# Four modulation slabs summed by VectorE instead of TensorE in a decoder layer on eight cores

## The chip, the cores and the metric

The kernel runs on all 8 cores of one Trainium2 chip, four cores on each of its two dies. Every core runs the same program on its own window of the sequence. The metric is the device time of the slowest core, in microseconds. Of 512 tokens a core owns 64; it computes keys and values for the whole window that ends with its own tokens, and everything behind that for its own tokens and a halo.

## What is computed

One layer of a decoder. Both of its halves are modulated by a vector `c`, and the change concerns the products of `c` with the modulation weights:

```python
def adaln(c, w, b):
    m = jax.nn.silu(c) @ w + b
    shift, scale, gate = jnp.split(m[:, None, :], 3, axis=-1)
    return shift, scale, gate

shift, scale, gate = adaln(c, mix_mod_w, mix_mod_b)
h = rmsnorm(x, mix_pre_g) * (1.0 + scale) + shift
y = token_mixing(h, w_in, ...)         # top-k attention, a state space layer (S5), gated linear attention (GLA)
x = x + gate * rmsnorm(y, mix_post_g)
shift, scale, gate = adaln(c, ffn_mod_w, ffn_mod_b)
h = rmsnorm(x, ffn_pre_g) * (1.0 + scale) + shift
y = conv_ffn(h, ffn_w_up, ffn_conv_w, ffn_conv_b, ffn_w_down)
x = x + gate * rmsnorm(y, ffn_post_g)
```

The token mixing projects h into q, k, v and an indexer for the attention, u for S5, and q, k, v, r and a low-rank gate for GLA. The attention uses, for each token, the 128 keys with the best scores of the indexer. All is float32.

## The kernel before

**Panels.** All weights are cut into panels of 128 x 2048 (1 MB). `EARLY` lists 37 panels in the order in which SyncE loads them (line 524), `EARLY_SLOTS` the place of each; 16 places (`PLACES`) of one panel exist: 0 to 3 are `ring`, 4 to 9 lie over the split h and the high parts and come free late, 10 and 11 are `r1`, 12 and 13 `r2`, 14 and 15 `r3`. Before a panel is loaded, SyncE waits until the panel before it in its place is used (`panel_free`). SyncE issues in order, so one wait holds all later loads. `LATE` is the list of the other 59 panels (gates gl0 to gl2, glu, branch, out, f7, up, down; line 539), and `FIRST_PLACES` and `MORE_PLACES` give the places that they take in turn.

**Slabs.** TensorE's program is written by hand in one order. A slab of 512 columns is two panels. k, v, gkq (GLA's k and q) and gv (GLA's v) are computed for the whole window with h and the weights both split into a high and a low part, three products for each: `channel_slab` and `token_slab`, all matmuls at line 1520. ScalarE makes the high part of a panel (`top`, line 663), VectorE or, for gkq and gv, GpSimd the low part (`low_part`, line 509), GpSimd in four pieces of 128 x 512. A slab of tokens has two halves of four token tiles, with 12 products in each. q and gr (GLA's r) are computed for own tokens alone (`tokens`).

**Folded slabs.** 24 panels hold modulation weights. Eight are multiplied at the start (`MOD_PANELS`). The other 16 are the slabs f0 to f7: f0 to f3 are the shift and scale of the second half, f4 and f5 the mixing's gate, f6 and f7 the second gate. `gemv_panel` multiplies a panel by silu(c) (`cpad`), 4 matmuls in four groups of columns of one bank; `rows_of(i, half)` calls it. ScalarE copies the bank's rows to `gemv` (`rows_copy`), and `folded(i)` on TensorE sums over the partitions with a vector of ones: for i < 4 with four products of one column each, else with one product of 512 columns. ScalarE copies the result (`folded` there) into `fmod` or `grow`.

**The order around the change.** TensorE: slab k with f1 and f2 between; `states`, `folded(2)`; slab v with the rows of f3 behind the tiles 1 and 3 of its first half, `folded(3)` behind the first tile of the second, and the rows of f4 behind tiles 1 and 3 of that; S5's output; q; `folded(4)`; the rest of S5's output; gkq with `s5_turn` between its halves (line 1641); z (the forget gate); gv with f5, `folded(5)`, and f6 in the same way; gr; `folded(6)`; then the heads' loop, i = 0 to 8, between whose parts `filler` puts GLA and the gates: gl0a, kt, gl0b, gatt, kv, gl1a, gl1b, o, gl2a, gl2b, glu, oT.

VectorE: S5's tables and state; 16 rounds of `topk` (lines 1284, 1286); the mask from them (lines 1298 to 1303, `mask_ready`); z's minimum (1310), the subtraction of the logarithm (1314), the running sums (1318, which also wait for `g_zero` from GpSimd), the chunks' last values, the tail (1326, `f_tail`); the silu of gr (1331); GLA's decayed q and k (1335 to 1337, `g_k`), for which kt on TensorE waits; then the heads.

ScalarE: high parts and copies in the order in which TensorE needs them; behind `top(gv.0)` it copies gk and gq, does z's absolute value, exponential and logarithm, and then `top(gv.1)`; behind gr the sigmoid (836) and the exponentials of the running sums (839 to 842).

`slow` is the bank in which rows and folds alternate; `SLOW` numbers its uses.

Of the kernel before, what the change touches and what calls it, by code (L numbers as in the profile page):

```python
# [78 lines left out]
def panels_of(*names):  # L79
# [6 lines left out]
         [PAN["f2"], PAN["v"], PAN["f2"] + 1, PAN["v"] + 1] + panels_of("f3", "f4", "q", "gkq") +  # L86
         [PAN["gv"], PAN["f5"], PAN["f5"] + 1, PAN["gr"] + 1, PAN["gv"] + 1, PAN["f6"], PAN["f6"] + 1, PAN["gr"]])
EARLY_SLOTS = {PAN[name] + i: s[i] for names, s in ((("f1", "f2", "f3", "f4", "f5", "f6"), (1, 2)), (("gkq",), (2, 3)),
                                                    (("q",), (0, 1)), (("k", "v", "gv"), (0, 3)), (("u",), (12, 3)),
                                                    (("f0",), (12, 13)), (("gr",), (0, 14)), (("iq",), (15,))) for name in names  # L90
# [19 lines left out]
FIRST_PLACES = (1, 2, 3, 4, 5, 6, 7, 8, 9, 0)  # L110
# [33 lines left out]
GEMV = MOD_PANELS + [PAN[f"f{i}"] + half for i in range(FOLDS) for half in range(2)]  # L144
# [9 lines left out]
SLOW = count_up([("mod", 1)] + [(f"{name}{i}", 1) for i in range(FOLDS - 1) for name in ("rows", "fold")] + [("pv", 1), ("gates", 2)] +  # L154
# [37 lines left out]
def build_program(nc):  # L192
# [19 lines left out]
    with ctx:  # L212
# [146 lines left out]
        gemv_used = sem("gemv_used")  # L359
# [49 lines left out]
        def rows_done(eng, i):  # L409
            eng.wait_ge(gemv_used, len(MOD_PANELS) + 2 * i + 2)  # L410
# [7 lines left out]
        def panel_at(p):  # L418

            region, first = next((r, f) for r, f in ((r3, 14), (r2, 12), (ring, 0)) if slot(p) >= f)  # L420
            return region[:, PW * (slot(p) - first):PW * (slot(p) - first) + PW]
# [69 lines left out]
        def panel_free(eng, p):  # L491

            first = p - p % 2 if p < PAN["iq"] else p - (p - PAN["k"]) % 2
            if p in GEMV:
                eng.wait_ge(gemv_used, GEMV.index(p) + 1)
            elif p == PAN["iq"]:
# [19 lines left out]
        def _(sp):  # L516
            for tt in range(NT):
                sp.dma_start(xtok[:, tt], x[P * tt:P * tt + P, :]).then_inc(x_in[tt], 16)
            for p in EARLY:
                if BEFORE[p] is not None:  # L520
                    panel_free(sp, BEFORE[p])
                elif p == PAN["gr"] + 1:
                    side_read(sp, SIDE["y"])
                sp.dma_start(panel_at(p), panels[p]).then_inc(panel_in[slot(p)], 16)
# [134 lines left out]
        def _(act):  # L659
# [137 lines left out]
            rows_copy(3)  # L797
            act.wait_ge(score_mul, HI)
            for tt in range(NT):
                acc_copy(ACC["v"] + tt, v_sb[:, tt])  # L800
                if tt == 0:
                    folded(3)
            rows_copy(4)
# [3 lines left out]
            folded(4)  # L807
# [21 lines left out]
            rows_copy(5)  # L829
            for tt in range(NT):  # L830
                acc_copy(ACC["gv"] + tt, gv[:, tt], scale=vcol[:, tt:tt + 1])
                if tt == 0:
                    folded(5)
            rows_copy(6)
            acc_read(act, ACC["gr"])
            act.activation(sr, acc(ACC["gr"])[:, :], ACT.Sigmoid).then_inc(r_sig, 1)
            folded(6)
# [1352 lines left out]
```

## Time and profile before

| | us |
|---|---|
| runs of the kernel | 415.12, 412.69, 415.0; median 415.0 |
| the profiled execution | 414.14 |
| its span on core 7, the slowest | 412.4 |
| spans of the cores 0 to 7 | 408.7, 406.4, 407.1, 408.4, 408.2, 409.7, 411.0, 412.4 |

The time of the profiled execution is 1.7 us longer than its span: what lies outside the program's instructions. Times in the trace count from the first instruction of the core that is shown, core 7 where nothing else is said. A busy time is a union, so overlapping records count once; the mean of a group is that of one record. A float32 matmul leaves two records in the trace.

### The profile page before, as it was taken

The numbers are of one execution on the slowest core, as the hardware profiler recorded it, in microseconds if no ns is written. First come the engines' busy times: TensorE is split into PE (matmuls) and PEld (weight loads), VectorE is DVE, ScalarE is ACT, GpSimd is POOL, SyncE is SP. The second block draws the span as 40 slices with busy tenths as digits, with TensorE's granted clock in tenths as the row PEclk, the third lists the DMA queues.
The fourth block names the chain that finished last, engine by engine and source line by source line (L and its number), as shares of the span: only waits on it lengthen the run. The fifth ranks groups of instructions, "written<-read, shape, count | busy, mean of one in ns | idle before, by whom it ended". The sixth has DMA issues, their size and how long they took to land.

```text
span 412.4 us, 6880 instructions; the slowest of 8 cores (406.4 to 412.4 us)
## 1 busy us (share of the span) xinstructions
PE 390.6 (95%) x2754; PEld 221.5 (54%) x2754; DVE 212.6 (52%) x568; ACT 156.7 (38%) x293; POOL 64.8 (16%) x94
## 2 busy tenths in 40 slices
PE   1899999999999999999999999999999999999994
PEld 1665676677676766866634544555345333344531
DVE  2589399999999999924003301032222403333731
ACT  4733244622340124371345544253122215433630
POOL 1000245003007016829000000000500000000000
PEclk9998999999999999999999996999999999999998
DMA  7999994209995967536699999999999999999901
GB/s 232 325 343 344 334 334 168 104 15 165 229 307 141 311 260 222 203 126 235 203 346 302 333 348 350 335 319 313 322 350 343 318 327 341 342 346 339 311 23 25
DMA packets 21600, 109.67 MB, mean 266 GB/s; under 512 B 2336, under 2 KB 2480, under 8 KB 13888
## 3 DMA queue, kind: packets, MB, share of 16 engines
q1 hardware_dynamic: 19168, 103.03, 74.2%
q0 software_dynamic: 2256, 6.05, 7.1%
q8 instruction: 22, 0.36, 0.5%
q10 hardware_dynamic: 144, 0.15, 0.1%
q14 instruction: 10, 0.08, 0.1%
HBM read 106.47 MB, written 1.57 MB: 262 GB/s over the span
## 4 chain that ended last, share of the span: by engine, by line
PE 71%; DVE 19%; issue 3%; ACT 3%; DMA 2%; SPq 0%; DVEq 0%; ACTq 0%
PE bank L1520 67%; DMA r<-x 2%; DVE work L1189 1%; DVE r_tmp L1008 1%; PE bank L2087 1%; DVE r_tmp L1011 1%; DVE r_tmp L1010 1%; DVE r_tmp L1009 1%; DVE r_tmp L1158 1%; PE bank L1648 1%; DVE r L1163 1%; DVE r_kv L1131 1%; ACT r_tmp L913 1%; DVE h_lo_r L1144 1%; DVE r_tmp L1161 1%
## 5 line engine op out<-in xcount | busy, mean ns | idle before, releaser
L1495 DVE SCALAR_TENSOR_TENSOR r_tmp<-r_u,cols_sb,r_tmp 128x64 f32<-128x64 f32 x88 | 20.8, 281 | 28.7 <-ACT r_tmp L976 27.2
L1520 PE MATMUL bank<-h_hi_r,highs_r 128*128 128x512 f32 x80 | 33.0, 412 | 1.5 <-ACT h_hi_r L663 1.5
L1520 PE MATMUL bank<-h_lo_r,highs_r 128*128 128x512 f32 x80 | 32.1, 401 | 0.2
L1520 PE MATMUL bank<-r,r_kv 128*32 128x256 f32 (+2 forms) x256 | 31.1, 449 | 0.6 <-ACT r_kv L663 0.6
L1520 PE MATMUL bank<-ring,r_s 128*32 128x256 f32 (+2 forms) x192 | 30.9, 474 | 0.0
L1520 PE MATMUL bank<-highs_r,h_hi_r 128*128 128x512 f32 (+1 forms) x72 | 28.5, 395 | 0.1
L1520 PE MATMUL bank<-highs_r,h_lo_r 128*128 128x512 f32 (+1 forms) x72 | 27.3, 379 | 0.0
L1520 PE MATMUL bank<-ring_r,h_hi_r 128*128 128x512 f32 (+1 forms) x72 | 27.2, 378 | 0.0
L1520 PE MATMUL bank<-h_hi_r,ring_r 128*128 128x512 f32 x64 | 25.1, 392 | 0.2 <-DVE ring_r L1141 0.2
L509 POOL TENSOR_TENSOR ring_r<-ring,highs_r 128x512 fp32r<-128x512 f32 x16 | 21.0, 1346 | 21.5 <-ACT highs_r L663 21.5
L663 ACT ACTIVATE r_ph<-bank 128x512 f32<-128x512 f32 (+2 forms) x21 | 10.8, 520 | 31.0 <-PE bank L1520 28.4
L1520 PEld LDWEIGHTS bank<-r,r_kv 128*32 128x32 f32 (+2 forms) x256 | 13.2, 123 | 17.4 <-issue 13.6
L1520 PE MATMUL bank<-r_kv,r_ph 128*128 128x64 f32 (+2 forms) x96 | 21.9, 387 | 0.4 <-ACT r_ph L663 0.4
L663 ACT ACTIVATE highs_r<-ring 128x2048 fp32r<-128x2048 f32 (+1 forms) x12 | 17.8, 1481 | 9.7 <-DMA ring<-panels 9.7
L1520 PEld LDWEIGHTS bank<-ring,r_s 128*32 128x32 f32 (+2 forms) x192 | 11.7, 129 | 18.2 <-issue 16.2
L1520 PE MATMUL bank<-ring,cpad 128*32 128x512 f32 x152 | 20.0, 604 | 1.4 <-DMA ring<-panels 1.1
L1403 DVE CUSTOM_DVE_ANT_0 r_tmp<-bank,mb 128x512 f32<-128x512 f32 x8 | 5.4, 687 | 29.3 <-PE bank L1520 29.3
L1520 PEld LDWEIGHTS bank<-h_hi_r,highs_r 128*128 128x128 f32 x80 | 15.2, 190 | 9.7 <-issue 6.9
L663 ACT ACTIVATE gemv<-bank 128x512 f32<-128x512 f32 x12 | 7.2, 597 | 34.8 <-PE bank L1520 28.7
L1520 PE MATMUL bank<-ring,r_kv 128*32 128x256 f32 (+1 forms) x168 | 19.9, 455 | 0.0
L663 ACT ACTIVATE r_kv<-bank 128x512 f32<-128x512 f32 (+1 forms) x16 | 9.2, 581 | 25.7 <-PE bank L1520 24.8
L1520 PEld LDWEIGHTS bank<-highs_r,h_hi_r 128*128 128x128 f32 x72 | 13.5, 188 | 8.3 <-issue 5.1
(358 smaller groups left out, 729.8 us busy)
## 6 DMA issues: line engine op xcount, KB each, us to landing
ring<-panels SPq DMA_DIRECT2D x48, 1024.0 KB, 12.5
r<-panels SPq DMA_DIRECT2D x24, 1024.0 KB, 20.0
h_hi<-panels SPq DMA_DIRECT2D x8, 1024.0 KB, 20.2
h_lo<-panels SPq DMA_DIRECT2D x8, 1024.0 KB, 19.2
highs<-panels SPq DMA_DIRECT2D x8, 1024.0 KB, 20.7
r<-x SPq DMA_DIRECT2D x4, 512.0 KB, 7.7
u_dram<-r_u POOLq DMA_DIRECT2D x1, 1024.0 KB, 5.2
r_u<-u_dram POOLq DMA_DIRECT2D x8, 128.0 KB, 10.2
```

The source lines that it names most:

```text
L509: eng.tensor_tensor(low_at(p)[:, cut], panel_at(p)[:, cut], high_at(p)[:, cut].bitcast(F32), ALU.subtract).then_inc(signal, 1)
L663: act.activation(dst, src, ACT.Copy, scale=scale).then_inc(signal, 1)
L913: act.activation((junk, junk_h)[i], src, ACT.Square, accum_out=stat[:, first + i:first + i + 1]).then_inc(y_sq, 1)
L1008: st.do(tt_(t[0], ar, br, ALU.mult))
L1009: st.do(tt_(t[1], ai, bi, ALU.mult))
L1010: st.do(tt_(t[2], ar, bi, ALU.mult))
L1011: st.do(tt_(t[3], ai, br, ALU.mult))
L1131: ts(hT[:, k], hT[:, k], pre[:, k:k + 1], mod[:, k:k + 1], ALU.mult, ALU.add).then_inc(h_whole, 1)
L1144: tt_(h_lo[:, k0 + k], hT[:, k0 + k], h_hi[:, k0 + k].bitcast(F32), ALU.subtract).then_inc(h_split, 1)
L1403: dve.tensor_tensor_reduce(logit[:, i % 2], side(n)[:, :], mb, -(DH ** -0.5), 3.0e38, ALU.add, ALU.min, amax[:, i:i + 1]).then_inc(side_ou ...
L1495: stt(cb[:, j % 2, r, q], uT[:, j % 2, r, q, 2 - back:2 - back + OWN], col("conv_w", (2 - back) * 2 * NF + ch), cb[:, j % 2, r, q], ALU.mu ...
L1520: ins = pe.matmul(dst, w, moving, start=start, stop=stop, **kw)
```

## The change

The slabs f3 to f6 (`BY_VECTOR`) are multiplied by VectorE. `row_sums_of(i)` accumulates the eight products of a 128 x 512 block of weights with silu(c)'s column, in one of two buffers in `r_ph`, each instruction waiting for the one before; `vector_used` counts the panels used. TensorE's `folded(i)` waits for both panels of slab i and takes the row sums in place of `gemv`. ScalarE's `rows_copy` of 3 to 6 is gone. VectorE does slabs 3 and 4 between the mask and z, 5 and 6 between the tail and the silu of gr.

On TensorE the rows of f3 to f6 are gone; `folded(3)` stands behind the first tile of gv's first half, `folded(4)` behind the first tile of its second half, `folded(5)` behind gr, and `folded(6)` in the heads' loop at i = 0 behind kt. In `filler`, gl2a stands ahead of o.

The loads between k and gr have another order and other places: q and gkq ahead of f3 and f4; f3 in `r1` (places 10 and 11, once S5's state is done); gkq and gv in places 0 and 3; f5 and f6 in places 14 and 1; gr in places 0 and 2. The late panels take the places 3 to 9, 0, 2, 1 first.

```diff
-         [PAN["f2"], PAN["v"], PAN["f2"] + 1, PAN["v"] + 1] + panels_of("f3", "f4", "q", "gkq") +
-         [PAN["gv"], PAN["f5"], PAN["f5"] + 1, PAN["gr"] + 1, PAN["gv"] + 1, PAN["f6"], PAN["f6"] + 1, PAN["gr"]])
-EARLY_SLOTS = {PAN[name] + i: s[i] for names, s in ((("f1", "f2", "f3", "f4", "f5", "f6"), (1, 2)), (("gkq",), (2, 3)),
-                                                    (("q",), (0, 1)), (("k", "v", "gv"), (0, 3)), (("u",), (12, 3)),
-                                                    (("f0",), (12, 13)), (("gr",), (0, 14)), (("iq",), (15,))) for name in names
+         [PAN["f2"], PAN["v"], PAN["f2"] + 1, PAN["v"] + 1] + panels_of("q", "gkq", "f3", "f4") +
+         [PAN["f5"], PAN["gv"], PAN["gv"] + 1, PAN["f5"] + 1, PAN["gr"] + 1, PAN["gr"], PAN["f6"], PAN["f6"] + 1])
+EARLY_SLOTS = {PAN[name] + i: s[i] for names, s in ((("f1", "f2", "q", "f4"), (1, 2)), (("f3",), (10, 11)),
+                                                    (("k", "v", "gkq", "gv"), (0, 3)), (("u",), (12, 3)),
+                                                    (("f5", "f6"), (14, 1)),
+                                                    (("f0",), (12, 13)), (("gr",), (0, 2)), (("iq",), (15,))) for name in names
...
-FIRST_PLACES = (1, 2, 3, 4, 5, 6, 7, 8, 9, 0)
+FIRST_PLACES = (3, 4, 5, 6, 7, 8, 9, 0, 2, 1)
...
-GEMV = MOD_PANELS + [PAN[f"f{i}"] + half for i in range(FOLDS) for half in range(2)]
+BY_VECTOR = (3, 4, 5, 6)
+VECTOR_PANELS = [PAN[f"f{i}"] + half for i in BY_VECTOR for half in range(2)]
+GEMV = MOD_PANELS + [PAN[f"f{i}"] + half for i in range(FOLDS) if i not in BY_VECTOR for half in range(2)]
...
+        def row_sums(i):
+            return r_ph[:, BW * ((i + 1) % 2):BW * ((i + 1) % 2) + BW]
...
             if p in GEMV:
                 eng.wait_ge(gemv_used, GEMV.index(p) + 1)
+            elif p in VECTOR_PANELS:
+                eng.wait_ge(vector_used, VECTOR_PANELS.index(p) + 1)
...
-                elif p == PAN["gr"] + 1:
+                elif p == PAN["f5"]:
                     side_read(sp, SIDE["y"])
+                elif p in (PAN["f3"], PAN["f3"] + 1):
+                    sp.wait_ge(state_ready, 2)
...
             folded(2)
-            rows_copy(3)
             act.wait_ge(score_mul, HI)
             for tt in range(NT):
                 acc_copy(ACC["v"] + tt, v_sb[:, tt])
-                if tt == 0:
-                    folded(3)
-            rows_copy(4)
             top(PAN["gkq"])
             act.wait_ge(toep_in, 16 * L)
             acc_copy(ACC["q"], qtok[:, :])
-            folded(4)
...
             act.wait_ge(valid_here, 48)
-            rows_copy(5)
+            folded(3)
+            act.wait_ge(vector_used, 1)
             for tt in range(NT):
                 acc_copy(ACC["gv"] + tt, gv[:, tt], scale=vcol[:, tt:tt + 1])
                 if tt == 0:
-                    folded(5)
-            rows_copy(6)
+                    folded(4)
             acc_read(act, ACC["gr"])
             act.activation(sr, acc(ACC["gr"])[:, :], ACT.Sigmoid).then_inc(r_sig, 1)
-            folded(6)
+            folded(5)
...
             act.activation(e3, tail, ACT.Exp, scale=1.0 / TAU).then_inc(g_dec, 1)
+            folded(6)
...
+            def row_sums_of(i):
+
+                if i == BY_VECTOR[0]:
+                    side_read(dve, SIDE["y"])
+                elif i >= BY_VECTOR[0] + 2:
+                    fold_done(dve, i - 2)
+                for half in range(2):
+                    p = PAN[f"f{i}"] + half
+                    panel_here(dve, p)
+                    for g in range(4):
+                        w, c = panel(p, BW)[:, g], cpad[:, 4 * half + g, 0:1]
+                        if half == g == 0:
+                            st.do(ts(row_sums(i), w, c, None, ALU.mult))
+                        else:
+                            ins = stt(row_sums(i), w, c, row_sums(i), ALU.mult, ALU.add)
+                            if g < 3:
+                                st.do(ins)
+                            else:
+                                ins.then_inc(vector_used, 1)
+                        if g < 3:
+                            st.settle()
+                        elif not half:
+                            dve.wait_ge(vector_used, VECTOR_PANELS.index(p) + 1)
+
+            row_sums_of(3)
+            row_sums_of(4)
...
                 cum.rearrange("p a (c t) -> p (a c) t", t=GC), ALU.subtract).then_inc(f_tail, 1)
+            row_sums_of(5)
+            row_sums_of(6)
...
-                slow_copied(pe, SLOW[f"rows{i}"])
+                slow_copied(pe, SLOW[f"fold{i}"] - 1)
+                row = gemv[:, 0]
+                if i in BY_VECTOR:
+                    pe.wait_ge(vector_used, VECTOR_PANELS.index(PAN[f"f{i}"]) + 2)
+                    row = row_sums(i)
...
             def in_v(half, tt):
-                if tt == 0:
-                    if half:
-                        folded(3)
-                    else:
-                        states(1)
-                elif tt % 2:
-                    rows_of(3 + half, tt // 2)
+                if tt == half == 0:
+                    states(1)
...
             def in_gv(half, tt):
-                if tt == 0 and half:
-                    folded(5)
-                elif tt % 2:
-                    rows_of(5 + half, tt // 2)
+                if tt == 0:
+                    folded(3 + half)
 
             token_slab("gv", in_gv)
             tokens(ACC["gr"], PAN["gr"], h_own, NK, BW, every, True)
-            folded(6)
+            folded(5)
...
-                      4: ("o", "gl2a"), 5: ("gl2b",), 6: ("glu",), 7: ("oT",)}
+                      4: ("gl2a", "o"), 5: ("gl2b",), 6: ("glu",), 7: ("oT",)}
...
                 for part in filler.get(i, ()):
                     gla(part)
+                if i == 0:
+                    folded(6)
```

## Rows read from the trace of the kernel before

**Rows 1.** The page's first line: the span and those of all cores.
```profile
span 412.4 us, 6880 instructions; the slowest of 8 cores (406.4 to 412.4 us)
```
**Rows 2.** The page's busy times, and tenths in 40 slices of 10.3 us.
```profile
PE 390.6 (95%) x2754; PEld 221.5 (54%) x2754; DVE 212.6 (52%) x568; ACT 156.7 (38%) x293; POOL 64.8 (16%) x94
...
DVE  2589399999999999924003301032222403333731
...
DMA  7999994209995967536699999999999999999901
```
**Rows 3.** The page's chain that ended last: shares of the span by engine.
```profile
PE 71%; DVE 19%; issue 3%; ACT 3%; DMA 2%; SPq 0%; DVEq 0%; ACTq 0%
```
**Rows 4.** TensorE's groups by form, 120 to 245 us; busy us, mean ns, idle before.
```profile
L1520 PE MATMUL bank<-ring,cpad 128*32 128x512 f32 x64 | 8.5, 605 | 0.0
...
L1520 PE MATMUL bank<-gemv,ones 128*1 128x512 f32 x6 | 3.1, 590 | 0.0
...
L1520 PE MATMUL bank<-ones,gemv 128*128 128x1 f32 x8 | 0.9, 239 | 0.0
```
**Rows 5.** TensorE's timeline, four places: start us, us, instruction.
```profile
167.34 0.49 PE L1641 MATMUL bank<-ident,r_tmp 128*128 128x128 f32 x3
...
176.86 0.48 PE L1520 MATMUL bank<-highs_r,h_hi_r 128*128 128x512 f32 x1
...
179.71 0.39 PE L1520 MATMUL bank<-highs_r,h_hi_r 128*128 128x512 f32 x1
...
404.72 1.89 PE L1520 MATMUL bank<-ring,r_u 128*64 128x512 f32 x8
```
**Rows 6.** VectorE's groups by form, 90 to 125 us: the indexer's scores.
```profile
L1189 DVE SCALAR_TENSOR_TENSOR work<-r_kv,iw,work 128x512 f32<-128x512 f32 x6 | 4.5, 750 | 0.3
...
L1191 DVE TENSOR_SCALAR work<-r_kv,iw 128x512 f32<-128x512 f32 x1 | 0.5, 505 | 0.0
```
**Rows 7.** VectorE's timeline, 170 to 196 us: the mask, z, the tail.
```profile
170.57 1.52 DVE L1299 TENSOR_SCALAR mb<-mb 128x512 f32<-128x512 f32 x1
172.13 1.66 DVE L1301 TENSOR_TENSOR mb<-mb,work 128x512 f32<-128x512 f32 x1
173.82 1.40 DVE L1303 TENSOR_SCALAR mb<-mb 128x512 f32<-128x512 f32 x1
176.71 1.61 DVE L1310 TENSOR_SCALAR r<-bank,cols_sb 128x512 f32<-128x512 f32 x2 [1.49 <-ACT r L821]
...
194.16 1.23 DVE L1326 TENSOR_TENSOR r<-stat,r 128x1024 f32<-128x1024 f32 x1
```
**Rows 8.** GpSimd's timeline, the low parts of gv's two panels.
```profile
170.45 5.88 POOL L509 TENSOR_TENSOR ring_r<-ring,highs_r 128x512 fp32r<-128x512 f32 x4 [1.68 <-ACT highs_r L663]
184.36 5.03 POOL L509 TENSOR_TENSOR ring_r<-ring,highs_r 128x512 fp32r<-128x512 f32 x4 [8.02 <-ACT highs_r L663]
```
**Rows 9.** SyncE's loads: landing times, 150 to 200 us; the first late load's issue.
```profile
DMA to landing us min/median/max: 4.8/6.2/8.2
...
198.16 0.39 SPq L539 DMA_DIRECT2D ring<-panels  x1
```
**Rows 10.** Core 6: VectorE's mask, and TensorE's first product of gv.
```profile
171.59 0.42 DVE L1299 TENSOR_SCALAR mb<-mb 128x512 f32<-128x512 f32 x1
172.04 0.69 DVE L1301 TENSOR_TENSOR mb<-mb,work 128x512 f32<-128x512 f32 x1
172.77 1.40 DVE L1303 TENSOR_SCALAR mb<-mb 128x512 f32<-128x512 f32 x1
...
178.59 0.48 PE L1520 MATMUL bank<-highs_r,h_hi_r 128*128 128x512 f32 x1
```
**Rows 11.** Core 4: a gap and the stretch behind it; then core 7, 249 us.
```profile
114.86 1.05 PE L1520 MATMUL bank<-ones,gemv 128*128 128x1 f32 x8 [1.31 <-ACT gemv L663]
...
115.90:119.30 3.40, 3.34 (x9) 2.68 (x9) 3.16 (x5) 1.47 (x1) 0.00 (x0) 0.50 1.03 320
...
248.90:255.70 6.80, 6.80 (x26) 2.83 (x24) 0.86 (x2) 3.79 (x8) 0.00 (x0) 0.50 0.99 342
```
**Rows 12.** Stretch view: us, busy PE, PEld, DVE, ACT, POOL, clock, DMA share, GB/s.
```profile
220.00:240.00 20.00, 20.00 (x171) 9.58 (x171) 4.11 (x15) 9.74 (x17) 0.00 (x0) 1.00 0.98 331
```

More of the change, by code:

```diff
@@ L153 @@
                  ("y", 1), ("yT", 1), ("z", 2), ("att", 2 * HA), ("norm", 2), ("upT", 2 * (PAIRS + 1)), ("last", 1)])
-SLOW = count_up([("mod", 1)] + [(f"{name}{i}", 1) for i in range(FOLDS - 1) for name in ("rows", "fold")] + [("pv", 1), ("gates", 2)] +
+SLOW = count_up([("mod", 1)] + [(f"{name}{i}", 1) for i in range(FOLDS - 1) for name in ("rows", "fold")
+                                if name == "fold" or i not in BY_VECTOR] + [("pv", 1), ("gates", 2)] +
                 [("rows7", 1), ("fold7", 1), ("gate_ffn", 1)])
@@ L358, in build_program @@
         mod_rows, mod_cols = sem("mod_rows"), sem("mod_cols")
-        gemv_used = sem("gemv_used")
+        gemv_used, vector_used = sem("gemv_used"), sem("vector_used")
         mod_ready, fmod_ready, grow_ready = sem("mod_ready"), sem("fmod_ready"), sem("grow_ready")
@@ L409, in rows_done @@
         def rows_done(eng, i):
[L410 removed]
+            eng.wait_ge(gemv_used, GEMV.index(PAN[f"f{i}"] + 1) + 1)
+        def row_sums(i):
+            return r_ph[:, BW * ((i + 1) % 2):BW * ((i + 1) % 2) + BW]
         def fold_done(eng, i):
@@ L418, in panel_at @@
         def panel_at(p):
-            region, first = next((r, f) for r, f in ((r3, 14), (r2, 12), (ring, 0)) if slot(p) >= f)
+            region, first = next((r, f) for r, f in ((r3, 14), (r2, 12), (r1, 10), (ring, 0)) if slot(p) >= f)
             return region[:, PW * (slot(p) - first):PW * (slot(p) - first) + PW]
@@ L1676, in folded @@
             def folded(i):
-                slow_copied(pe, SLOW[f"rows{i}"])
+                slow_copied(pe, SLOW[f"fold{i}"] - 1)
[3 more added lines that the diff above has]
+                    row = row_sums(i)
                 if i < 4:
-                    gemv_columns(gemv[:, 0], slow, 0, slow_done)
+                    gemv_columns(row, slow, 0, slow_done)
                 else:
-                    mm(slow[32 * (i - 4):32 * (i - 4) + 1, :], ones[:, 0:1], gemv[:, 0], True, True, slow_done)
+                    mm(slow[32 * (i - 4):32 * (i - 4) + 1, :], ones[:, 0:1], row, True, True, slow_done)
             def dots(h):
@@ L1860, in _ @@
             tokens(ACC["q"], PAN["q"], h_own, NK, BW, every, True)
-            folded(4)
             s5_output((2, 3))
```

## Prediction

> **What bounds the kernel now.** I read the cores first: they differ by 6 us, core 7 is last and sets the time [rows 1]. Then the head of the page: TensorE is busy 95% of the span, while VectorE is full until about 175 us and mostly empty behind that; the DMA engines have a hole between 60 and 100 us and half-empty slices around 180 us, and are full from 206 to 390 us [rows 2]. The chain that ended last is 71% TensorE and 19% VectorE [rows 3]. So what TensorE no longer does is time saved, if nothing that it waits for comes later. The change moves work from TensorE to VectorE just where VectorE stops being full, so the question is read in the stretch of 118 to 212 us, from the slab v to the end of gr, on the timelines of the engines.
>
> The profiled execution took 414.1 us, 1.7 more than its span, and lies 0.2% under the median of the three runs, 415.0. About 1% is what a measurement of this kernel can tell from no change. The sum is made on core 7 against 414.1.
>
> **What goes from TensorE.** The folded slabs 3 to 6 are eight panels; their 64 matmul records keep TensorE busy for 8.5 us, and the overlap with their neighbours taken off it is 1.0 us a panel, so 8.0 us [rows 4]. All folds stay: fold 3 is 0.9 us for its eight records, each of folds 4 to 6 is 3.1 / 3 = 1.0 us [rows 4]. They only move: 3 from v to gv, 4 from behind q to gv, 5 behind gr, 6 into the heads. ScalarE loses four copies of the rows, off its path. Before the gv slab begins TensorE is therefore relieved of four panels (4.0), fold 3 (0.8) and fold 4 (0.86): it could come there 5.66 us earlier, at 171.2 instead of 176.9 us [rows 5].
>
> **What VectorE gets, and who waits.** A slab is one TENSOR_SCALAR and seven SCALAR_TENSOR_TENSOR of 128x512. The same shapes took 505 and 751 ns [rows 6]; with 0.04 us between chained instructions a slab is 0.5 + 7 x 0.75 + 8 x 0.04 = 6.1 us. Slabs 3 and 4 stand behind the mask, whose last instruction ends at 173.82 + 1.40 = 175.2 us [rows 7]. Nothing in the rounds ahead of it depends on what TensorE drops, so VectorE doesn't come earlier. Slab 3 is then done at 181.3 us at best.
>
> TensorE asks for it in program order: `folded(3)` stands behind the first token tile of the gv slab. That tile is 12 products, and took from 176.86 to 179.7 us [rows 5]; 5.66 us earlier its end is 174.1 us. From there TensorE, with all of gv, gr and the heads queued behind the wait, stands until slab 3 is summed: 7.2 us at least. The 5.66 us won ahead of it are gone, and 1.5 us of the rest with them.
>
> I look next for what makes slab 3 later still. GpSimd computes the low parts of the gv panels in four pieces each, at 170.45 and 184.36 us [rows 8]. The first is held by the new place of gv.0: its load now waits until the first half of gkq has been used (the turn of y behind it stood at 167.3, so 161.7 us now [rows 5]), takes 4.8 us to land as the fastest loads here do [rows 9], and 1.9 us of ScalarE for the high part, so it starts at about 169 and not 5.66 us earlier; TensorE would wait some 2 us for its pieces, inside the longer wait for slab 3. The second hangs on ScalarE's queue behind z, moves with TensorE, and comes at 184.36 - 5.66 = 178.7 us, in the middle of slab 3. Beside GpSimd's pieces VectorE is slowed: on core 7 the mask's TENSOR_SCALAR took 1.52 and its TENSOR_TENSOR 1.66 us [rows 7], on core 6, where the piece had not begun, 0.42 and 0.69 us [rows 10], so 0.97 us more for each instruction of two inputs. No row has a SCALAR_TENSOR_TENSOR of two tensors beside GpSimd; its bounds are 0.75 and 0.75 + 0.97 = 1.72 us. I take the upper one, from the TENSOR_TENSOR, which is nearest in what it reads. By 178.7 us the first of slab 3's second half is under way, three remain: 3 x 0.97 = 2.9 us. Slab 3 ends at 181.3 + 2.9 = 184.2 us.
>
> The Trainium skill (SBUF — State Buffer, section on SBUF's two separate sides) says that VectorE and GpSimd share a port pair under an exclusive lock, held for a whole instruction, and that a VectorE instruction with two SBUF inputs takes part in it against a GpSimd one that reads SBUF. By that rule the accumulating instructions block, and slab 3 ends at 184.2 us; were it not so, at 181.3 us.
>
> The sum on core 7: before, the second tile of gv began at 179.7 us. Now it begins after slab 3, 0.1 us of signalling and fold 3 (0.8): 184.2 + 0.9 = 185.1 us, 5.4 us late. Behind it the other four panels are gone (-4.0), fold 4 stands for fold 5 (nothing), and fold 5 for fold 6 behind gr; fold 6 follows among the heads and is the extra 0.95 us. Net 5.4 - 4.0 + 0.95 = +2.3 us. Without the contention it is -0.6 us. With one piece more meeting slab 3 and 0.5 us more in the mask it is +3.8 us.
>
> **The clock.** TensorE's granted clock falls from the upper to the lower level after idleness: on core 4 a gap of 1.31 us at 114.9 us was followed by 3.4 us at 0.50, with the 512-column products half as fast [rows 11]. A wait of 7 to 10 us should do no less. One such stretch on busy work costs 3.4 / 2 = 1.7 us; core 7 has one of 6.8 us already, at 249 us, so two, 3.4 us, is the upper end; none is the lower, if it falls inside the wait. I take one. Then 414.1 + 2.3 + 1.7 = 418.1 us.
>
> **The rest of the change costs nothing by this reading.** z, the running sums and the tail run on VectorE behind slab 4. Their twelve instructions, from L1310 to L1326, are 7.6 us of work; the first two and the last stand in the rows [rows 7], slab 4 is 6.1 and one more contended, so the tail ends near 199 instead of 195.4 us; it is read by ScalarE only after gr, about 213 us. Slab 5 follows until 205, before `folded(5)` needs it. The places 14 and 1 make f6.0 and f6.1 wait for slab 5's halves, so slab 6 ends near 213 us, before fold 6, and before ScalarE has the exponentials that kt waits for, which hang on gr as they did. On SyncE's queue all gate panels are behind f6.1, which waits for VectorE until about 205 us; the first gate panel was issued at 198 us before [rows 9]. It lands near 213 us, as TensorE is ready for it. From there the stream of panels is some 6 to 7 us later than it was. At 331 GB/s a panel is 3.2 us [rows 12], the full slices of the DMA engines end at 392 us and the last panel was used at 404.7 us [rows 2, 5]: about 10 us of slack cover it. With that cover gone each microsecond of the stream would cost one. "gl2a" ahead of "o" only frees two panels 4 us earlier, in a stretch with no wait for a load; "o" has no reader on TensorE before "oT". Nothing.
>
> **Rivals.**
> The wait is hidden and the 8 us are kept. For it: VectorE is half idle from 180 us on [rows 2]. Against it: the rounds and the mask end at 175.2 us whatever TensorE does. It would take 414.1 - 8.0 = 406.1 us.
> The wait is there but bare: no contention, no slower clock. 414.1 - 0.6 = 413.5 us. On core 6 the mask ended at 174.2 us, 4.4 us ahead of gv against 1.7 on core 7 [rows 5, 7, 10], so there 3 us would be gained; if core 7 loses its slow stretch of 6.8 us too, 410 us. For it: the overlap with GpSimd hangs on half a microsecond.
> It is worse than forecast: slab 3 meets all four pieces and the mask is later (+3.8), and TensorE's lower level is held for two stretches (+3.4): 421.3 us. It decides if the pieces for gv.1 begin before 178 us.
> The loads decide: gl0 is later than TensorE's first need. Here gl0.0 is due at 213 to 215 us; each panel more ahead of it costs 3.2 us on top, 421.3 us again. For it: SyncE's queue now stands behind VectorE. Against it: four gate panels are issued within 3 us once it is free.
>
> **How the numbers follow.** The forecast 0.62, its own range 415.5 to 421; hidden 0.07; bare 0.19; worse by clock, contention or loads 0.12. Faster by over 1% (below 410.9): the hidden case and a quarter of the bare one, 0.12. Slower by over 1% (above 419.2): the worse case and a third of the forecast's range, 0.32. Within 1%: 0.56. The range 409.5 to 422 leaves out the hidden case and the far tail.
>
> **What would show it.** Eight records of SCALAR_TENSOR_TENSOR and TENSOR_SCALAR for slab 3 right behind the mask's last; a gap of TensorE of 7 to 10 us, ended by VectorE, behind the first 12 products of gv; instructions of slab 3 at 1.7 us beside GpSimd's pieces; a granted clock of 0.5 behind the gap; gr ending at about 213 us on core 7; gaps for ring panels at gl0 under 1 us. It is wrong if that gap is under 4 us, if instructions beside GpSimd stay at 0.75 us, or if TensorE waits for loads by more than 2 us in all behind gr.

## The result, and the profile after

The changed kernel took 420.9 us (median of 4 runs, three of them between 418.5 and 420.9); the kernel before, run beside it, 415.1 us. The ratio of the two is 1.015, with a 95% interval of 1.011 to 1.020: slower by 4.5 to 8 us. The forecast was 418.1 us, the range 409.5 to 422. The profiled execution took 420.9 us. In the fourth run, 464.8 us, the cores of one die had a lower clock than the others, and such runs are left out of every ratio here.

The page's first line, the busy times, three of the rows of slices and the chain, to be laid beside [rows 1 to 3]:

```profile
span 418.9 us, 6785 instructions; the slowest of 8 cores (410.6 to 418.9 us)
...
PE 383.0 (91%) x2690; PEld 222.4 (53%) x2690; DVE 243.8 (58%) x600; ACT 154.2 (37%) x289; POOL 65.4 (16%) x94
...
DVE  1689499999999999999953121023322402334631
...
PEclk9998999999989999977999999999999999999998
DMA  8999995229684398506799999999999999999971
...
PE 55%; DVE 32%; DMA 5%; issue 4%; ACT 3%; SPq 0%; DVEq 0%; ACTq 0%
```

TensorE is busy 7.6 us less, and the span is 6.5 us longer. VectorE is now full until about 210 us, not 175. The chain has lost 16 points of TensorE and gained 13 of VectorE: the end is set by waits. `PEclk` falls to 7 in two slices, 178 to 199 us. The slowest core is now 5. Its waits, and one of core 3, from TensorE's timeline (core 5 first; the bracket is the idle time and what ended it):

```profile
147.34 0.64 PE L1555 MATMUL bank<-r,r_tmp 128*32 128x128 f32 x16 [3.69 <-POOL r_tmp L630]
...
179.01 0.50 PE L1555 MATMUL bank<-highs_r,h_hi_r 128*128 128x512 f32 x1 [0.72 <-POOL ring_r L518]
...
187.94 1.84 PE L1555 MATMUL bank<-ones,r_ph 128*128 128x1 f32 x8 [7.96 <-DVE r_ph L1326]
...
224.18 1.94 PE L1555 MATMUL bank<-h_hi,r_s 128*64 128x512 f32 x8 [1.54 <-DMA h_hi<-panels]
```

```profile
217.44 3.12 PE L1555 MATMUL bank<-ring,r_s 128*64 128x512 f32 x8 [2.57 <-DVE r_u L1366]
```

There are five kinds of wait, of which the sum of the prediction has one. In the order of time: the first products of S5's output wait for GpSimd's copy of `r_tmp`, which stands behind VectorE's state (3.7 to 4.5 us, all cores). The pieces of gv's low part (0.2 to 0.7 us each). Fold 3 waits for slab 3: 7.96 us on core 5, 8.09 on core 1, 1.24 on core 2, none on the other five. And gl0's first product waits for a bank that VectorE frees with the silu of gr (line 1366), which now stands behind slab 6: 2.0 to 3.7 us on cores 2, 3, 4, 6 and 7. The load of gl0.1 comes last: 0.4 to 1.5 us on cores 0, 1, 4, 5 and 6.

VectorE's timeline on core 5, which answers to [rows 6, 7]:

```profile
173.17 1.55 DVE L1305 TENSOR_TENSOR work<-work,mb 128x512 f32<-128x512 f32 x1
174.64 1.50 DVE L1306 TENSOR_SCALAR mb<-mb 128x512 f32<-128x512 f32 x1
176.17 1.66 DVE L1308 TENSOR_TENSOR mb<-mb,work 128x512 f32<-128x512 f32 x1
177.86 1.38 DVE L1310 TENSOR_SCALAR mb<-mb 128x512 f32<-128x512 f32 x1
179.17 0.47 DVE L1324 TENSOR_SCALAR r_ph<-r,cpad 128x512 f32<-128x512 f32 x1
179.68 8.12 DVE L1326 SCALAR_TENSOR_TENSOR r_ph<-r,cpad,r_ph 128x512 f32<-128x512 f32 x7
187.72 2.40 DVE L1324 TENSOR_SCALAR r_ph<-ring,cpad 128x512 f32<-128x512 f32 x1
190.16 5.48 DVE L1326 SCALAR_TENSOR_TENSOR r_ph<-ring,cpad,r_ph 128x512 f32<-128x512 f32 x7
...
213.39 0.49 DVE L1324 TENSOR_SCALAR r_ph<-r,cpad 128x512 f32<-128x512 f32 x1 [4.07 <-DMA r<-panels]
...
219.75 0.68 DVE L1366 TENSOR_TENSOR r_u<-r_u,bank 128x512 f32<-128x512 f32 x1
```

Alone the seven accumulating instructions take 5.48 us (slab 4, the last row but two); in slab 3 they take 8.12. One by one, those of slab 3 take 0.75 us, or 1.63 beside a piece of GpSimd's. All four instructions of the mask are stretched too, so it ends at 179.2 us. Slab 6 begins 4.07 us late, because f6.0 is not there, and the silu is the very next instruction behind it.

VectorE was held up even ahead of the mask. Four short instructions between the rounds met the pieces of gkq's second panel on GpSimd; core 5 after, and the same four on core 7 before:

```profile
163.07 4.00 DVE L1300 TENSOR_SCALAR r_u<-r_u,cols_sb 128x128 f32<-128x128 f32 x4
...
161.91 5.07 POOL L518 TENSOR_TENSOR ring_r<-ring,highs_r 128x512 fp32r<-128x512 f32 x4 [10.08 <-ACT highs_r L674]
```

```profile
162.99 0.87 DVE L1293 TENSOR_SCALAR r_u<-r_u,cols_sb 128x128 f32<-128x128 f32 x4
```

In the changed kernel three of the four are stretched on cores 1 and 5 alone, the two with the wait of 8 us. On core 5 the loss is 3.1 us here, 3.9 in the mask and 2.65 in slab 3. Without these 9.7 us slab 3 would have ended at 178.1 us (an estimate from these rows), ahead of TensorE at 180.0. By this estimate the contention with GpSimd makes the whole of this wait.

SyncE's issues on core 5 show why slab 6 is late, and answer to [rows 9]:

```profile
192.51 7.69 SPq L535 DMA_DIRECT2D ring<-panels  x3
206.19 0.33 SPq L535 DMA_DIRECT2D r<-panels  x1
209.34 0.33 SPq L535 DMA_DIRECT2D ring<-panels  x1
211.93 0.39 SPq L550 DMA_DIRECT2D ring<-panels  x1
```

The first group is f5.1 and gr.1, which wait for slab 4's halves, and gr.0, which waits for gv.0; 206.19 and 209.34 are f6.0 and f6.1, behind slab 5's halves; 211.93 is gl0.0, issued at 198.16 before. Its new place, 3, is that of gv.1, so here it waited for TensorE to finish gv; so it did on cores 0, 1, 3, 5 and 7, while on 2, 4 and 6 it went out right behind f6.1. It landed at 220.3 us, against 204.5 before, 8.4 us after its issue against 6.3.

The windows of core 3 give the clock (us, busy PE, PEld, DVE, ACT, POOL, granted clock, DMA share, GB/s), as in [rows 11]:

```profile
146.40:149.80 3.40, 3.33 (x64) 3.21 (x64) 3.26 (x8) 0.00 (x0) 3.40 (x4) 0.50 0.99 299
177.10:187.30 10.20, 9.87 (x25) 6.99 (x26) 9.95 (x9) 6.52 (x7) 7.31 (x6) 0.50 0.14 57
218.10:221.50 3.40, 3.40 (x10) 0.73 (x8) 3.11 (x7) 0.00 (x0) 0.00 (x0) 0.50 1.01 306
```

Each stretch at 0.50 (1.2 of 2.4 GHz) stands behind one of the waits. The long one is on cores 0, 1, 3, 5 and 7; on core 3 it is nearly all busy, so it alone costs 9.87 / 2 = 4.9 us. That core has no wait for fold 3, and ends only 3.2 us ahead of core 5: the two prices are alternatives.

The account, core 5 after against core 7 before. TensorE's timeline, first product of gv and turn of kt (core 5 after), and that turn on core 7 before:

```profile
175.12 0.48 PE L1555 MATMUL bank<-highs_r,h_hi_r 128*128 128x512 f32 x1
...
227.91 1.09 PE L1940 MATMUL bank<-ident,r 128*128 128x128 f32 x8
```

```profile
219.22 1.09 PE L1909 MATMUL bank<-ident,r 128*128 128x128 f32 x8
```

The gv slab begins at 175.1 us, not 176.9 [rows 5]: 1.7 us won. The turn of kt begins at 227.9, not 219.2: 8.7 us lost. Between the two, the four panels that are gone give 4.0 back. Against them stand the pieces of gv's low part, 0.46 + 0.72 = 1.2; the wait for slab 3, 8.0; half clock on 5.36 us of busy work behind it, 2.7; one fold more, 0.95; and the load of gl0.1, 1.5. That is 14.35 - 4.0 = 10.35, and 8.7 + 1.7 = 10.4 was measured. Behind kt, fold 6 adds 1.0, and core 7's stretch of 6.8 us at half clock [rows 11] is absent, 3.4 us: 8.7 + 1.0 - 3.4 = 6.3 of the 6.5 us.

### The profile page after: what moved, and what is told of

The parts are those of the page before. It is cut to its first block, busy times and chain, and to the rows that moved or that the text cites. A ratio compares the mean times of both kernels' runs of the same rounds, so it can differ in the third digit from the quotient of the medians.

```text
span 418.9 us, 6785 instructions; the slowest of 8 cores (410.6 to 418.9 us)
## 1 busy us (share of the span) xinstructions
PE 383.0 (91%) x2690; PEld 222.4 (53%) x2690; DVE 243.8 (58%) x600; ACT 154.2 (37%) x289; POOL 65.4 (16%) x94
## 4 chain that ended last, share of the span: by engine, by line
PE 55%; DVE 32%; DMA 5%; issue 4%; ACT 3%; SPq 0%; DVEq 0%; ACTq 0%
PE bank L1555 51%; DVE work L1293 3%; DMA h_hi<-panels 3%; DVE stat L1291 3%; DVE r_ph L1326 2%; DMA r<-x 2%; DVE r_tmp L1015 1%; DVE r_tmp L1016 1%; DVE r_tmp L1018 1%; DVE r_tmp L1017 1%; PE bank L2120 1%; DVE r L1272 1%; PE bank L1755 1%; DVE r_u L1300 1%; DVE r_tmp L1165 1%
## 5 line engine op out<-in xcount | busy, mean ns | idle before, releaser
L1555 PE MATMUL bank<-ring,r_s 128*32 128x256 f32 (+2 forms) x224 | 37.1, 474 | 0.0
L1555 PE MATMUL bank<-highs_r,h_hi_r 128*128 128x512 f32 (+1 forms) x72 | 29.4, 408 | 1.2 <-POOL ring_r L518 1.2
L1555 PE MATMUL bank<-highs_r,h_lo_r 128*128 128x512 f32 (+1 forms) x72 | 28.5, 396 | 0.0
L1555 PE MATMUL bank<-ring_r,h_hi_r 128*128 128x512 f32 (+1 forms) x72 | 28.5, 396 | 0.0
L518 POOL TENSOR_TENSOR ring_r<-ring,highs_r 128x512 fp32r<-128x512 f32 x16 | 22.4, 1428 | 19.7 <-ACT highs_r L674 19.7
L1555 PEld LDWEIGHTS bank<-ring,r_s 128*32 128x32 f32 (+2 forms) x224 | 14.0, 129 | 21.5 <-issue 17.8
L1555 PEld LDWEIGHTS bank<-highs_r,h_hi_r 128*128 128x128 f32 x72 | 14.5, 201 | 6.0 <-POOL ring_r L518 2.3
L1555 PEld LDWEIGHTS bank<-h_lo_r,highs_r 128*128 128x128 f32 x80 | 15.4, 192 | 4.2 <-DVE h_lo_r L1151 0.8
L1555 PEld LDWEIGHTS bank<-r_kv,r_ph 128*128 128x128 f32 (+2 forms) x96 | 12.8, 189 | 7.6 <-issue 5.9
L1555 PEld LDWEIGHTS bank<-ring_r,h_hi_r 128*128 128x128 f32 x72 | 14.4, 200 | 2.6
```

The lines of the kernel that those rows point to most:

```text
L518: eng.tensor_tensor(low_at(p)[:, cut], panel_at(p)[:, cut], high_at(p)[:, cut].bitcast(F32), ALU.subtract).then_inc(signal, 1)
L1555: ins = pe.matmul(dst, w, moving, start=start, stop=stop, **kw)
```

## The experiments

Each ratio is to the kernel before on the same chip, with its 95% interval behind it.

**b_less34.** The kernel before, with 32 of 512 columns in the products of f3 and f4, so that most of those two slabs is left out.

```diff
-                mm(dst[...], cpad[:, 4 * half + g], w[:, g], ...)
+                cols_ = 32 if p in panels_of("f3", "f4") else BW
+                mm(dst[..., 0:cols_], cpad[:, 4 * half + g], w[:, g, 0:cols_], ...)
```

> The kernel before, with the products of f3 and f4 cut to 32 of 512 columns (most of their sums are left out). Theory A: these rows stood in front of a wait that is there anyway, for GpSimd's copy of u_pair behind VectorE's state, so TensorE comes to S5's output 4 us earlier and stands there for 3 to 4 us; the time falls by 0 to 1 us (ratio 0.997 to 1.002), and GpSimd's copy ends a gap of about 3.5 us near 147 us. Rival: the rows are worth their 4 us, ratio 0.990, no such gap.

1.002 (1.000 to 1.004): nothing, though the four panels are about 0.8 us shorter each. Core 3, TensorE's timeline:

```profile
148.77 0.65 PE L1520 MATMUL bank<-r,r_tmp 128*32 128x128 f32 x16 [1.25 <-POOL r_tmp L619]
```

So most of the panels of f3 and f4 lay beside VectorE's state: what TensorE drops there, it waits. The kernel before, core 7, GpSimd's copy and TensorE's first product that reads it:

```profile
146.02 0.81 POOL L619 COPY r_tmp<-r_u 128x256 f32<-128x256 f32 x2
...
148.30 0.62 PE L1520 MATMUL bank<-r,r_tmp 128*32 128x128 f32 x16
```

There the copy ended at 146.8 us, 1.5 us before its use. The folds stayed in this run, and 0.2 us of each panel, so the gap is 1.2 to 2.0 us, not the 3 to 4 expected, nor the 3.7 or more of the changed kernel. Some 1 us does arrive at gv (the table below), and is spent later: seven of the eight cores have a stretch of 6.8 us at half clock at about 247 us, in the profile of before one.

**b_less56.** The same edit for f5 and f6.

> The kernel before, with the products of f5 and f6 cut to 32 of 512 columns (most of their sums are left out). All theories: nothing of VectorE or GpSimd is waited for between z and gr, so the 4 us are won, ratio 0.989 to 0.992, gr ends 4 us earlier. If the sum of panels is wrong, less. It is the other half of the ledger of the eight panels.

0.994 (0.9915 to 0.997): 2.4 us gained of some 3.2. These panels are on the path. The stretch at 245 us is there on three cores; b_fill and v56_fill explain it.

**a_zero_low.** The changed kernel, with GpSimd's subtractions for gv's low parts replaced by memsets; the low part of gv's weights is left out.

```diff
+                if p in panels_of("gv"):
+                    eng.memset(low_at(p)[:, cut].bitcast(F32), 0.0).then_inc(signal, 1)
+                    continue
                 eng.tensor_tensor(low_at(p)[:, cut], panel_at(p)[:, cut], ...)
```

> The changed kernel, with GpSimd's subtractions for gv's low parts replaced by memsets to zero (the low part of gv's weights is left out). Theory A, the port: beside a GpSimd instruction with SBUF inputs VectorE's row sums take 1.2 to 1.8 us instead of 0.75; beside a memset they don't. Then each of the 28 accumulating instructions is 0.76 to 0.8 us, slab 3 is done 2 to 4 us earlier, the gap in front of fold 3 shrinks by as much where there is one, z and slabs 5 and 6 come 6 us earlier, and the time falls by 3 to 6 us (ratio to before 1.000 to 1.008). Rival: the accumulating form is slow by itself or by the panel's place; it stays at 1.1 to 1.2 us in slabs 3 and 4 and the time stays at 1.015.

1.001 (0.999 to 1.004), so 5.7 us less than the changed kernel. Slab 3 on core 3, first with the memsets, then in the changed kernel:

```profile
171.84 5.47 DVE L1329 SCALAR_TENSOR_TENSOR r_ph<-r,cpad,r_ph 128x512 f32<-128x512 f32 x7
```

```profile
172.85 9.16 DVE L1326 SCALAR_TENSOR_TENSOR r_ph<-r,cpad,r_ph 128x512 f32<-128x512 f32 x7
```

3.7 us a slab, for slabs 3 and 4 alike: each slab met four pieces. GpSimd's four memsets there:

```profile
172.39 1.92 POOL L519 MEMSET ring_r<- 128x512 f32 x4 [5.63 <-ACT highs_r L677]
```

They write the same bytes, but read nothing and are shorter (1.92 us for four; the subtractions took 6.32). All 28 accumulating instructions are back at 0.75 us, also those beside a memset. The wait for fold 3 is 3.5 us on core 0, 1.6 on core 7 and none elsewhere: on these two cores the four instructions between the rounds met gkq's pieces, which still subtract (4.0 us for 0.9), as they did on cores 0 and 1 of a_six_late below, with waits of 7.1 and 2.1 us. The stretches of 10.2 us at half clock are gone. So are TensorE's gaps for gv's pieces, on all cores. The 5.7 us are therefore the contention, these gaps and the slower clock behind either, together. On core 5 the contention is the larger part, by the estimate above; on core 3, where the long stretch stood behind a gap for a piece, this run doesn't part them.

**v56.** The kernel before, with slabs 5 and 6 alone by VectorE, 5 behind the mask and 6 behind the tail, and the old places and loads.

```diff
+BY_VECTOR = (5, 6)
...
             ts(mb, mb, -1.0, BIG, ALU.add, ALU.mult).then_inc(mask_ready, 1)
+            row_sums_of(5)
...
             tt_(tail..., ALU.subtract).then_inc(f_tail, 1)
+            row_sums_of(6)
```

> The kernel before, with slabs 5 and 6 alone summed by VectorE (5 behind the mask, 6 behind the tail); 3 and 4, the loads, the places and the order of the heads as before. Theory A: slabs 3 and 4 are what cost: their rows were covered on TensorE, and on VectorE they delay everything behind the mask. Then this keeps the 4 us of b_less56: ratio 0.988 to 0.994, slab 5 done by 182 us and slab 6 by 202 us, no wait of TensorE for either. Rival: any row sums on VectorE in this stretch come back as waits (fold 5, or the silu of gr in front of gl0): ratio 0.998 to 1.01, with a gap ended by VectorE.

0.993 (0.991 to 0.9955), 2.9 us under the kernel before and 9 under the changed one. No gap of TensorE is ended by VectorE; slab 6 ends at 199 to 203 us and the silu of gr at 206 to 210. The same arithmetic on the same engine is a gain here, with half as much of it, asked for late, and with the old loads; no run parts these three. How far each kernel is, on core 3, from its timelines (in brackets: from the end of GpSimd's copy, which VectorE's start sets and the edits don't):

| kernel | copy ends | gv begins | heads begin |
|---|---|---|---|
| before | 145.8 | 176.0 (30.2) | 211.8 (66.0) |
| b_less34 | 148.3 | 177.4 (29.1) | 213.2 (64.9) |
| b_less56 | 146.5 | 177.3 (30.8) | 210.0 (63.5) |
| changed | 146.0 | 175.9 (29.9) | 213.7 (67.7) |
| v56 | 146.5 | 176.9 (30.4) | 207.9 (61.4) |

v56 has all of its 4 us and more at the heads; the ratio shows 2.9.

**a_fold_late, a_six_late, a_both.** The first moves folds 3 and 4 down, the second moves slab 6 behind the silu, and the third does both.

```diff
             def in_gv(half, tt):
-                if tt == 0:
-                    folded(3 + half)
+                if tt == 0 and half:
+                    folded(3)
             token_slab("gv", in_gv)
+            folded(4)
```

> The changed kernel with fold 3 behind the first tile of gv's second half and fold 4 behind the whole of gv, so that TensorE reaches fold 3 some 4 us of products later. Theory A (three waits, each of which takes what the one ahead of it gives back): the wait of 8 us for slab 3 on cores 1 and 5 shrinks to 1 to 4 us, but VectorE's queue (slabs 5 and 6, then silu of gr) ends when it did, so the gap ahead of gl0 ended by VectorE's silu multiply grows by 1 to 3 us there; the ratio to the kernel before is 1.009 to 1.014, against 1.015 for the whole change. Theory B (the wait for fold 3 is the one loss that counts): the whole 8 us of core 5 come back less what gr then meets, ratio 0.998 to 1.003. Theory C (the lower clock decides, the waits only happen to stand beside it): no gain, 1.015, with the stretches at 0.5 where they were.

```diff
             row_sums_of(5)
-            row_sums_of(6)
...
+                if i == 1:
+                    row_sums_of(6)
```

> The changed kernel with slab 6 no longer ahead of silu of gr on VectorE: it is summed among the heads' rows and folded on TensorE two heads later. Theory A: the gap ahead of gl0 that VectorE's silu multiply ends (2.0 to 3.7 us on cores 2, 3, 4, 6, 7) goes, the gap for fold 3 on cores 1 and 5 stays at about 8 us; since core 5 is the last core and has no such gap, the ratio falls little, 1.010 to 1.014. Theory B (only the wait for fold 3 counts): 1.015, unchanged. Theory C (the clock decides): 1.015, unchanged.

> The changed kernel with both edits: folds 3 and 4 later, slab 6 among the heads. Theory A (the waits are in series, and one alone only hands its time on): both gaps gone or under 1.5 us, the ratio 1.000 to 1.006, lower than the sum of the two single edits would give; what is left over the expected gain is the contention with GpSimd and the wait for the turned y that GpSimd copies. Theory B (fold 3 alone): the same as with folds late alone. Theory C (the clock): 1.012 to 1.015.

Measured: 1.015 (1.010 to 1.020), 1.016 (1.012 to 1.021) and 1.018 (1.015 to 1.021). Neither wait, nor both together, gives anything back; theory A, that they hand time to each other and that taking both away pays, fell. The timelines say what took their place: TensorE's first product of gl0, in this order on core 3 of a_fold_late, core 7 of a_six_late and core 0 of a_both:

```profile
219.63 3.68 PE L1555 MATMUL bank<-ring,r_s 128*64 128x512 f32 x8 [6.53 <-DVE r_u L1366]
```

```profile
218.58 3.42 PE L1559 MATMUL bank<-ring,r_s 128*64 128x512 f32 x8 [6.32 <-DMA ring<-panels]
```

```profile
212.34 1.13 PE L1559 MATMUL bank<-r_kv,r_ph 64*128 64x512 f32 x4
218.94 3.68 PE L1559 MATMUL bank<-ring,r_s 128*64 128x512 f32 x8 [5.47 <-DMA ring<-panels]
```

In all three TensorE is there at 212 to 213.5 us and starts at about 219. With the silu out of the way (in a_both VectorE had done it at 212.8 us) the releaser is the load of gl0.0, which landed at 218.9. It is the last link of SyncE's chain: slab 5's halves, f6.0, f6.1, gl0.0. It was issued at 204.9 and took 14.0 us to land, with f6.0 and f6.1 ahead of it and eight more panels issued before it landed. The first product took 3.4 to 3.7 us for 1.9 of work: half clock again. Theory C, that only the clock decides, isn't excluded by these three.

**a_three.** a_both, and the two panels of f6 loaded behind the four of gl0.

```diff
-            for p in EARLY:
+            for p in EARLY[:-2]:
                 early(p)
             for n, load in enumerate(LATE):
+                if n == 4:
+                    early(PAN["f6"])
+                    early(PAN["f6"] + 1)
```

> The changed kernel with folds 3 and 4 later, slab 6 among the heads, and the two panels of slab 6 loaded behind the four of gl0 instead of ahead of them. Theory D (formed after the three runs in which one or two waits were taken away and nothing came back: ahead of gl0 two chains end within 1 us of each other, VectorE's queue to silu of gr and the load of gl0.0, which stands behind slab 5 and the two panels of f6; whichever is taken away, the other holds TensorE to about 219 us): with all three edits gl0.0 lands before TensorE needs it at 213 us, the gap of 4.4 to 6.1 us goes, and the ratio falls from 1.018 to 1.002 to 1.008. Theory C (the lower clock decides, the gaps don't): 1.013 to 1.018, as before. Rival E (slab 6 now comes late for its fold, or the queue of loads loses at its end what it gains here): 1.010 to 1.016, with a gap ended by VectorE's sums or by loads further on.

1.006 (1.002 to 1.010), from 1.018: theory D holds, and theory C, which expected 1.013 or more, falls. Core 0, the same two groups, without a gap and at full speed:

```profile
209.55 1.13 PE L1565 MATMUL bank<-r_kv,r_ph 64*128 64x512 f32 x4
210.61 1.94 PE L1565 MATMUL bank<-ring,r_s 128*64 128x512 f32 x8
```

What is left on the last core, 3, is the wait behind the state (3.7), two pieces of gv (1.3) and one load (2.0).

**a_three_zero.** a_three with the memsets of a_zero_low, and what that leaves out.

> The three edits and, besides, GpSimd's subtractions for the low parts of gv's panels replaced by memsets of zero, which leaves out the low part of gv's weights. Theory D: the contention that stretches slabs 3 and 4 is covered once the folds stand later, so this is worth only the gaps for the low parts themselves (about 2 us): 0.996 to 1.002. Rival (contention still sets the end of slab 5, and by it the loads): 4 us or more below the kernel with the three edits alone, 0.990 to 0.995.

0.996 (0.993 to 0.999): another 0.010, or 4 us, on an interval that makes it 2 to 6. Theory D had priced it at 0.996 to 1.002, the rival at 0.995 or less; the middle lies between them, so how much of it is the gaps for the pieces and how much the earlier slabs stays open. Even with the folds and loads moved and gv's low part left out, eight panels less on TensorE give 1.7 us.

**b_fill.** The kernel before, with `("gl2a", "o")` for `("o", "gl2a")` at i = 4.

> The kernel before with one part of the change alone: gl2a ahead of the GLA output among the heads. My prediction priced it at nothing. Theory A: ratio 0.998 to 1.002, and no new gap of TensorE behind the heads. Rival: the GLA output has a reader that it now reaches later (the norm of o, then oT), and a gap of 1 to 3 us appears ahead of oT; ratio 1.003 to 1.007.

0.998 (0.9965 to 1.000), as priced. But at the place where core 7 of before ran at half clock [rows 11] this kernel shows, on core 7 and the seven others alike:

```profile
248.90:255.70 6.80, 6.80 (x64) 3.25 (x60) 0.00 (x0) 0.66 (x2) 0.00 (x0) 1.00 1.00 336
```

**v56_fill.** v56 and that swap.

> The kernel before with slabs 5 and 6 alone by VectorE, and gl2a ahead of the GLA output. The first alone was 0.993, the second alone 0.998 within its interval of nothing. If they are independent: 0.990 to 0.994; if the second only fills a wait that the first has not got: 0.993.

The first ratio was 0.985 with an interval of 0.977 to 0.992, too wide to part 0.985 from 0.991. The same kernel in more executions:

> The kernel before with slabs 5 and 6 alone by VectorE and gl2a ahead of the GLA output, timed again in more rounds, since its first ratio, 0.985, has a wide interval. If the two parts are independent: 0.990 to 0.994, the first ratio being low by chance. If they help each other: 0.983 to 0.988 again.

0.986 (0.984 to 0.989): 408.3 against 413.8 us, below v56's interval, the fastest kernel here. Independent parts would give 0.993 x 0.998 = 0.991, so they help each other, though not by much more than the noise. The page of v56 has the stretch of 6.8 us at half clock at about 245 us on cores 1, 2, 4, 6 and 7; v56_fill_again has it on none. Core 7 of v56, TensorE's timeline and the window:

```profile
243.58 1.12 PE L1551 MATMUL bank<-r_kv,r_ph 64*128 64x512 f32 x2 [0.44 <-ACT r_ph L671]
244.63 0.49 PE L1551 MATMUL bank<-r 128*128 128x128 f32 x2
...
245.89 0.69 PE L1551 MATMUL bank<-r,r_s 64*64 64x128 f32 x4
...
249.21 3.57 PE L1551 MATMUL bank<-highs,r_s 128*64 128x512 f32 x8
```

```profile
238.00:245.60 7.60, 7.16 (x61) 3.91 (x60) 1.66 (x6) 5.86 (x11) 0.55 (x1) 1.00 1.02 342
245.70:252.50 6.80, 6.80 (x26) 2.90 (x27) 0.85 (x2) 3.79 (x8) 0.00 (x0) 0.50 0.98 319
```

Core 3 of v56_fill_again, where gl2a's wide products follow the gap instead:

```profile
243.79 1.94 PE L1551 MATMUL bank<-highs,r_s 128*64 128x512 f32 x8
```

With "o" next, narrow products follow the narrow ones of the heads and the gap of 0.44 us, and the clock falls on some cores: on five here, on seven in b_less34, but on one in the kernel before, whose order and gap are the same. With gl2a next it falls on none of eight cores in b_fill, v56_fill_again and the changed kernel. So in these profiles it came only with "o" next; what decides on which cores no row shows. The price is 6.8 / 2 = 3.4 us on the cores that have it, and the ratios differ by 0.007, 2.8 us.

## Why the prediction was right, and where it was wrong

**The sum came out 2.8 us low, inside the range, but not by its own terms.** The direction and the cause (VectorE late, GpSimd beside it, a slower clock behind the wait) were right; three steps missed. Against the sum, slab 3 was done 3.6 us later, the clock cost 1.0 more and the load of gl0.1 1.5; core 7's own stretch of 3.4 us was gone, for which the prediction had no reason. That this offset brought the time so near is luck.

**The relief ahead of gv: wrong.** "It could come there 5.66 us earlier, at 171.2" was 0.5 us on core 7 (176.3) and 1.7 on core 5; on core 3, where the clock fell behind the wait, 0.3 (the table). The step took all four panels and two folds as path. The row that speaks against it was in the trace: GpSimd's copy for S5 ended at 146.8 us, 1.5 us before TensorE used it. So of the 4.8 us ahead of the copy no more than 1.5 could be won, and with fold 4, which stands behind it, 2.4. The wait for slab 3 was forecast on core 7 and came on cores 1 and 5 (1.2 us on core 2), since TensorE reached fold 3 not at 174.1 but at about 180.

**When slab 3 is done: right in mechanism, low in size.** The forecast was 184.2 us; it was 187.8 on core 5. Alone an instruction took 0.752 us and a slab 5.95 to 6.0 (6.1 forecast). On cores 1 and 5 the order was the one forecast: gv.0's pieces in the mask, gv.1's in slab 3's second half. "Three remain: 3 x 0.97 = 2.9 us" measured 2.65 there, three instructions at 1.63 us for a forecast of 1.72. But the mask lost 3.9 us, not the 3.0 of core 7 before, the instructions between the rounds 3.1 where core 7 lost nothing, and the first of slab 4 another 1.9. "The rounds and the mask end at 175.2 us whatever TensorE does" left out that the change also moves GpSimd's pieces, and these reach into the rounds: the mask ended at 179.2. On cores 0, 2, 3 and 7 the mask was free, gv.0's pieces met slab 3 and gv.1's slab 4, and each lost 3.6 to 3.7. The rule of the Trainium skill (SBUF — State Buffer, the section on the two sides), which says that one of the pair blocks for the other's whole instruction, is borne out in kind: 9.16 us for seven beside GpSimd's subtractions, 5.47 beside its memsets, so on core 3 slab 3 takes 3.7 us less in a_zero_low.

**The wait for fold 3 on the core that is last: right.** 7.2 to 10 us were named, 7.96 measured, behind the first 12 products of gv.

**The clock: right in kind, too small.** "I take one" stretch of 3.4 us, 1.7 us. Core 5 had one of 10.2 us, of which 5.4 were busy, 2.7 us; cores 0, 3 and 7, without that wait, had it on busy work, at 4.8 to 5.0. On six cores a further stretch follows the wait behind the state.

**"The rest of the change costs nothing": wrong.** It holds for z, the tail, slab 5 and the late stream of loads, whose slack did cover 6 to 7 us (the last panels cost 0.5 us on core 2, nothing elsewhere). It fails for the silu of gr, which the prediction did not place at all: it is the instruction behind slab 6, and gl0 needs its bank. And it fails for gl0.0: "It lands near 213 us" was 212.8 to 220.3. The issue of f6.1, behind slab 5, was forecast for about 205 us and came at 202.1 to 209.3. Two things were not in the step: that gl0.0 in gv.1's place waits for the end of gv, so that on core 5 what delays TensorE delays this load (issued at 211.9); and that, with f6.0 and f6.1 ahead of it and the next panels behind, it is 8.0 to 10.9 us from issue to landing, 5.9 to 7.0 before. The rival "the loads decide" named the right queue; core 5 hid it, since TensorE was as late as the load (220.7 against 220.3). On core 5 three chains end at gl0 within half a microsecond (the load at 220.3, the silu at 220.4, TensorE's own products at 220.8), on cores 2, 3, 4, 6 and 7 the load and the silu within 0.8: that is why moving one or two of them gave back nothing, and moving all three gave 5 us against a_both.

**The swap of gl2a and o: time right, reading wrong.** It was called nothing because no wait stood there. It removes a fall of the clock, 3.4 us on each core that has it. In the change it did its share unseen: no core of the changed kernel has the stretch at 249 us. "Bare" had allowed for the loss of core 7's stretch, but for no reason.

Left open: what each of GpSimd's pieces costs once the folds stand late, and what the new order and places of the loads cost, which were not run by themselves. And whether S5's output could begin earlier with VectorE's state ahead of other work wasn't tried.

## What to carry to other kernels

Work taken off the bounding engine is worth nothing up to the next wait that the work had covered: before pricing it, look at each operand's ready time behind the cut, not only at waits that the profile already shows. Where a gain is missing and a wait is visible, find every chain that ends at that place; removing one of three level chains looks like proof that it did not matter. Look, too, at what the helper engine runs beside: a third engine's work that moves by a microsecond can land on it. And a helper engine gets the work that is asked for late: two slabs gave 3 us, four lost 6.

## What the runs showed of the hardware

VectorE beside GpSimd's reading subtractions of 128x512: a SCALAR_TENSOR_TENSOR of 128x512 went from 0.75 to between 1.63 and 1.85 us, a TENSOR_SCALAR of 128x128 from 0.28 to 1.3, and one of 128x512 from 0.48 to 2.40 on two cores. GpSimd's four subtractions took 6.0 to 6.9 us there, 5.0 to 5.2 elsewhere. Beside its memsets of 128x512 every SCALAR_TENSOR_TENSOR stayed at 0.75; a few TENSOR_SCALARs of 0.42 to 0.48 us took 0.58 to 0.82.

TensorE's granted clock fell with TensorE almost wholly busy. On core 3 it was 0.50 for 10.2 us with 9.87 busy; ahead of it stood narrow products (16 partitions, then 128x128), the first products of gv and a gap of 0.54 us. In the heads a gap of 0.44 us between narrow products was followed by a fall on five of eight cores of v56 and on one of the kernel before, and with wide products behind the same gap on none. The Trainium skill (TensorE: Matmul & The Clock Gate, Part 1) has the lower clock as the default that activity lifts. The trace agrees on core 5, where the clock fell within the wait of 7.96 us; on core 3 the clock was as low with TensorE 9.87 of 10.2 us busy.
